# A reordered output projection in a two-block transformer kernel: which engine splits its last weight unit, and in what order TensorE takes the first two

**Profiler page.** How to read it: one execution, slowest core, us unless ns; L and a number is a source line. 1 busy time by engine, 2 the same in 40 slices (tenths; PEclk the granted TensorE clock), 3 DMA queues, 4 the chain that set the end, 5 groups by cost and what they waited for, 6 DMA issues and landing times.

```text
span 1788.5 us, 25563 instructions
## 1 busy us (share of the span) xinstructions
PE 1752.5 (98%) x9906; PEld 1504.7 (84%) x9911; DVE 1185.2 (66%) x1590; ACT 917.2 (51%) x1239; POOL 278.5 (16%) x153
## 2 busy tenths in 40 slices
PE   8999999999999999999999999999999999999999
PEld 7757888899897788878888988888888889888887
DVE  5767756778677776576666774666676667746665
ACT  4554444555455444455445855544554458655443
POOL 3000300376241040000000641000000006410000
PEclk9999999999999999999999999999999999999999
DMA  9314655554502576536555432655555655326552
GB/s 299 110 56 157 212 188 189 156 179 154 205 1 71 159 232 208 188 118 204 192 191 176 155 118 82 215 190 192 167 190 189 193 180 165 119 76 216 192 192 100
DMA packets 203966, 293.96 MB, mean 164 GB/s; under 512 B 6426, under 2 KB 169728, under 8 KB 203888
## 3 DMA queue, kind: packets, MB, share of 16 engines
q1 hardware_dynamic: 200768, 285.62, 49.1%
q0 software_dynamic: 2688, 6.47, 1.4%
q10 hardware_dynamic: 432, 0.79, 0.1%
HBM read 291.81 MB, written 1.05 MB: 164 GB/s over the span
## 4 chain that ended last, share of the span: by engine, by line
PE 91%; DVE 5%; ACT 2%; issue 1%; POOL 1%; DMA 0%; SPq 0%; ACTq 0%; DVEq 0%
PE acc L1941 29%; PE pg L1941 13%; PE pg L2009 13%; PE pg L2013 12%; PE pg L2012 6%; PE pg L2010 6%; PE pg L2526 1%; PE acc L2438 1%; PE pg L2234 1%; DVE w_lo L1311 1%; ACT w_hi L815 1%; PE pg L2422 1%; PE pg L2424 1%; DVE stats L1366 1%; PE pg L2055 1%
## 5 line engine op out<-in xcount | busy, mean ns | idle before, releaser
L1311 DVE TENSOR_TENSOR w_lo<-w_raw,w_hi 128x2048 fp32r<-128x2048 f32 x233 | 543.7, 2334 | 171.1 <-ACT w_hi L815 170.9
L815 ACT CAST w_hi<-w_raw 128x2048 fp32r<-128x2048 f32 x270 | 515.7, 1910 | 63.4 <-PE pg L1941 23.2
L1941 PE MATMUL acc<-w_hi,op 128*128 128x512 f32 x1600 | 518.9, 394 | 1.7 <-issue 1.7
L2009 PE MATMUL pg<-op,w_hi 128*128 128x512 f32 x960 | 382.6, 399 | 7.2 <-DVE op L1329 4.0
L2013 PE MATMUL pg<-op,w_hi 128*128 128x512 f32 x960 | 380.1, 396 | 0.0
L1941 PEld LDWEIGHTS acc<-w_hi,op 128*128 128x128 f32 x1600 | 302.2, 189 | 67.7 <-issue 8.0
L1941 PE MATMUL acc<-w_lo,op 128*128 128x512 f32 x800 | 313.0, 391 | 0.0
L717 POOL TENSOR_TENSOR w_lo<-w_raw,w_hi 128x2048 fp32r<-128x2048 f32 x37 | 170.5, 4615 | 723.6 <-DVE w_lo L1311 625.6
L2012 PE MATMUL pg<-op,w_lo 128*128 128x256 f32 x960 | 267.6, 279 | 0.0
L2010 PE MATMUL pg<-op,w_lo 128*128 128x256 f32 x960 | 266.6, 278 | 0.0
L1941 PE MATMUL pg<-op,w_hi 128*128 128x256 f32 x1200 | 226.4, 286 | 3.4 <-DVE op L1337 1.2
(11 more groups left out here) (329 smaller groups left out, 1789.5 us busy)
## 6 DMA issues: line engine op xcount, KB each, us to landing
w_raw<-in_mlp_w SPq DMA_DIRECT2D x64, 1024.0 KB, 5.4
w_raw<-in_ffn_w_gate SPq DMA_DIRECT2D x44, 1024.0 KB, 5.3
w_raw<-in_ffn_w_up SPq DMA_DIRECT2D x44, 1024.0 KB, 5.3
w_raw<-in_ffn_w_down SPq DMA_DIRECT2D x44, 1024.0 KB, 4.9
w_raw<-in_ssm_w_in SPq DMA_DIRECT2D x24, 1024.0 KB, 5.4
w_raw<-in_w_in SPq DMA_DIRECT2D x20, 1024.0 KB, 5.1
w_raw<-in_attn_w_in SPq DMA_DIRECT2D x9, 1024.0 KB, 9.6
w_raw<-in_ssm_w_out SPq DMA_DIRECT2D x8, 1024.0 KB, 4.8
```

Of the source, the lines that this page charges most:

```text
L815: act.copy(w_hi[:, u % RING, :], w_raw[:, u % RING, :]).then_inc(hi_ready, 1)
L1311: dve.tensor_tensor(w_lo[:, s, :], w_raw[:, s, :], w_hi[:, s, :].bitcast(F32), ALU.subtract) \
L1941: ins = pe.matmul(psum, l, r, start=first and i == 0, stop=last and i == 2)
L2009: pe.matmul(bank, hi, joined, start=k == 0, stop=False)
```

**Timings so far.**

- median of 3 runs: 1790.4 us (1790.4 to 1791.1)
- profiled execution: 1790.4 us, span 1788.5 us
- TensorE matmul (PE): 1752.5 us busy, 98%
- VectorE (DVE): 1185.2 us, 66%
- ScalarE (ACT): 917.2 us, 51%
- GpSimd (POOL): 278.5 us, 16%
- chain that ended last: PE 91%, DVE 5%, ACT 2%, issue 1%, POOL 1%
- mean granted TensorE clock: 0.995

**Reference program.**

```python
def second_block(x, ...):
    for l in range(DEPTH):                       # DEPTH = 2
        x = x + 0.5 * swiglu(rms_norm(x, ffn1_norm[l]), ...)
        h = rms_norm(x, mix_norm[l])
        a, g, q, k, v = jnp.split(h @ w_in[l], splits, axis=-1)
        conv_out = conv_module(a, g, conv_w[l], conv_b[l], conv_norm[l])
        # u = a*sigmoid(g); causal depthwise conv, 31 taps; y = conv + b
        # conv_out = silu(rms_norm(y, conv_norm)), 512 channels
        ...
        # a = p[:, :, 0] - lam * p[:, :, 1]      differential attention
        diff_out = diff_attention(q, k, v, rel_bias, lam, lam_init, subln_norm[l])
        x = x + jnp.concatenate([conv_out, diff_out], axis=-1) @ w_out[l]
        x = x + 0.5 * swiglu(rms_norm(x, ffn2_norm[l]), ...)
```

**Patch.** In both layers the low part of the output projection's fourth unit is made by GpSimd instead of VectorE. ScalarE's cast of that unit no longer stands between the two halves of the convolution's normalization but behind them. TensorE takes four pieces (twelve matmuls) of the second output unit ahead of the spread of the deviation, and the second four pieces of the first unit behind it. The multiplication by `nlam` in the attention's mix takes another instruction form, with a broadcast operand in place of a second scalar.

```diff
--- before.py
+++ after.py
@@ -174,7 +174,7 @@
 
 def by_pool(u):
 
-    return U_SSM + 2 <= u < U_SSM + 17 or any(U_MIX[l] + 2 <= u < U_MIX_OUT[l] + OUT_UNITS - 1 for l in range(DEPTH))
+    return U_SSM + 2 <= u < U_SSM + 17 or any(U_MIX[l] + 2 <= u < U_MIX_OUT[l] + OUT_UNITS for l in range(DEPTH))
 
 
 
@@ -797,7 +797,7 @@
                 pool.tensor_tensor(rbias[:, h, :], rbias[:, h, :], blk_const("causal"), ALU.add) \
                     .then_inc(bias_ready, 1)
             for l in range(DEPTH):
-                for u in range(U_MIX[l] + 2, U_MIX_OUT[l] + OUT_UNITS - 1):
+                for u in range(U_MIX[l] + 2, U_MIX_OUT[l] + OUT_UNITS):
                     split(u)
 
 
@@ -1287,10 +1287,8 @@
                     if c % 2 == 1:
                         link(ins)
                         act.copy(op_hi[:, 7 + c:9 + c, :], c32[:, c - 1:c + 1, :]).then_inc(c_hi, 1)
-                    if c == 1:
-                        split(U_MIX_OUT[l] + 3)
                 link(act.activation(part[:, 0:1], lnb[:, 0:1], ACT.Sqrt))
-                for n in range(2, OUT_UNITS):
+                for n in range(1, OUT_UNITS):
                     split(U_MIX_OUT[l] + n + 2)
                 turn_columns(f"ffn2_{l}", COL["ffn2"] + 8 * l, 4 * (5 + 3 * l))
                 swiglu(U_FFN[2 * l + 1], HG_FFN[2 * l + 1])
@@ -1836,8 +1834,10 @@
                         dve.wait_ge(mixT_done, k - 1)
                     b0, b1 = (2 * h) % 4, (2 * h + 1) % 4
                     for a, z, qt in ((0, P, 0), (P, 384, 1)):
-                        link.mark(dve.tensor_scalar(mixed[:, a:z], prob2[:, b1, a:z], r2[:, 2 * h + 1, qt:qt + 1],
-                                                    nlam[:, l:l + 1], ALU.mult, ALU.mult))
+                        link.mark(dve.scalar_tensor_tensor(out=mixed[:, a:z], in0=prob2[:, b1, a:z],
+                                                           scalar=r2[:, 2 * h + 1, qt:qt + 1],
+                                                           in1=nlam[:, l:l + 1].broadcast_to([P, z - a]),
+                                                           op0=ALU.mult, op1=ALU.mult))
                     for a, z, qt in ((0, P, 0), (P, 384, 1)):
                         link.all_but(1 - qt)
                         ins = dve.scalar_tensor_tensor(out=pmix[:, k % 2, a:z], in0=prob2[:, b0, a:z],
@@ -2626,19 +2626,21 @@
                         ins = pe.matmul(pg[:, 1, t:t + 1], osq[:, c, t * P:(t + 1) * P], ones_m,
                                         start=c == 0, stop=c == 3)
                 ins.then_inc(csum, 1)
-
-                pe.wait_ge(cconv, 3 * l + 3)
-                for i in (2, 3, 6, 7):
-                    ins = output_part(u, 12, i, True, False)
-                ins.then_inc(unit_done, 1)
                 take(u + 1)
                 pe.wait_ge(o2_ready, 2 * l + 2)
+                for i in (0, 1, 4, 5):
+                    output_part(u + 1, 14, i, False, False)
                 pe.wait_ge(crstd, l + 1)
                 for t in range(TT):
                     ins = pe.matmul(pg[:, 1, T + t * P:T + (t + 1) * P], cdev[:, t:t + 1].broadcast_to([P, P]),
                                     ident[:, :], start=True, stop=True)
                 ins.then_inc(cspread, 1)
-                for i in range(8):
+
+                pe.wait_ge(cconv, 3 * l + 3)
+                for i in (2, 3, 6, 7):
+                    ins = output_part(u, 12, i, True, False)
+                ins.then_inc(unit_done, 1)
+                for i in (2, 3, 6, 7):
                     ins = output_part(u + 1, 14, i, False, False)
                 ins.then_inc(unit_done, 1)
                 for n in range(2, OUT_UNITS):
```

**Estimate beforehand.** TensorE was taken as the bound (98% busy). Exchange and new instruction form counted zero; the fourth unit's split cost 1.4 to 1.5 us per layer, twice: +3.0 us, 1793.4 us, range 1792.0 to 1797.2.

**Outcome.** New time over old: 1.0135, so slower.

The changed kernel takes 1814.0 us (median of 4 runs, 1812.5 to 1815.5) against 1790.4 us (1787.4 to 1791.1): 1.0135 times the time before, 95% interval 1.0117 to 1.0152, so 23.6 us slower. The profiled execution took 1812.0 us, its span 1810.2 us.

The account below looks back on a forecast made before the run.

Parts of the forecast that it names:

- the sixteen changed instructions: VectorE's multiplication by `nlam` in its new form: sixteen instructions of about 0.5 us that TensorE doesn't wait for, zero.
- a clock drop: At the new gap ahead of the last output unit: another 2.3 us per layer, 1798.0 us; slower overall had 0.42.
- The price of the last unit's split: Fourth output unit: GpSimd's split takes 4.52 us after the later cast, until 1101.8; TensorE waits about 1.1 us.
- The 0.3 us: Behind the last unit: part of a 0.65 us delay of the residual sums that may reach the next feed-forward.
- 3.0 had been summed: Whole change: 1.4 to 1.5 us per layer from the fourth unit's split, twice, +3.0 us.
- The exchange of matmuls on TensorE: Output projection: twelve matmuls of the second unit ahead of twelve of the first, operands ready by then, zero.

**Why the prediction was wrong.**

**The main cause.** The forecast was 1793.4 us, 3.0 us more than before; the changed kernel took 1814.0 us, 23.6 us more. The new form of the multiplication by `nlam` reads two tensors from SBUF, the attention weights and the broadcast factor, where the old one read one tensor and two per-partition scalars. Where such an instruction of VectorE met a running split of GpSimd, it lasted until just after that split's end. Two of the four pairs in each layer, one pair for each head, fall into GpSimd's splits and take 7.3 and 4.1 us instead of 0.86; ScalarE's exponentials, the transpositions and the product with the values come late, and TensorE stands still for 3.55 and 3.3 us in the first layer, 3.55 and 3.17 in the second. With the new form alone in the kernel of before the time was 1809.3 us, 1.16% more (1.00 to 1.31%); with the same form and the factor in PSUM it was 1790.2 us, 0.00% more (-0.09 to 0.10%). Most of the loss of 1.35% is this one operand.

**The step that failed.** The prediction said that the sixteen changed instructions took about 0.5 us each, that TensorE doesn't wait for them, and so put them at zero. Both halves are true of the kernel before and of no use for the one after. The price was taken over from the old form, without a look at where the new one's second operand lies, and TensorE's not waiting was taken to hold whatever the instructions cost. The runs show two pairs of 7.3 and 4.1 us in each layer in its place, and 20 us more for the kernel with this form alone. The trace of before held what was needed, in GpSimd's and VectorE's timelines of the first layer:

```profile
1044.88 9.17 POOL L717 TENSOR_TENSOR w_lo<-w_raw,w_hi 128x2048 fp32r<-128x2048 f32 x2 [10.49 <-ACT w_hi L815]
```

```profile
1045.61 0.74 DVE L1822 SCALAR_TENSOR_TENSOR arena<-pg,arena 128x128 f32<-128x128 f32 x2
...
1047.12 0.86 DVE L1839 TENSOR_SCALAR acc<-arena 128x128 f32<-128x128 f32 x2
1047.89 0.73 DVE L1843 SCALAR_TENSOR_TENSOR arena<-arena,acc 128x128 f32<-128x128 f32 x2
...
1049.11 1.01 DVE L1792 SCALAR_TENSOR_TENSOR acc<-arena,pcol,acc 128x256 f32<-128x256 f32 x2
```

VectorE works undisturbed inside a split here, and every instruction with two large operands has one of them in PSUM (`pg`, `acc`); `mixed` itself lies there. The old multiplication had a single tensor operand, in SBUF (`arena`). Reading a changed instruction's operands by where they lie, beside what GpSimd does in that stretch, would have shown that the new one is the first of its kind in it. And the same trace had the price, in the first block: the subtraction at L1448 has both inputs in SBUF, and two of its 76 ran into additions of GpSimd and took 2.89 and 2.88 us, each until 0.5 to 0.6 us after the addition's end, where the median is 0.69. First the summary of L1448 (count; minimum, median and maximum in ns), then one of the two and the addition beside it:

```profile
L1448 DVE TENSOR_TENSOR op<-h,op x76: 691/693/2892, 160.6 to 1776.7; 128x512 fp32r<-128x512 f32 x76
```

```profile
193.03 2.89 DVE L1448 TENSOR_TENSOR op<-h,op 128x512 fp32r<-128x512 f32 x1
```

```profile
190.92 4.44 POOL L734 TENSOR_TENSOR X<-X,bias_row 128x1024 f32<-128x1024 f32 x1
```

The Trainium skill states the mechanism, in "SBUF — State Buffer", section "Who interferes with whom": "A DVE instruction with two SBUF inputs contends with a GpSimd instruction that reads SBUF, not with one that only writes it: its second input comes through the shared read interface." The runs agree: 7.26 and 4.06 us with both inputs in SBUF, 0.75 us with one of them in PSUM, GpSimd's split running in each case.

**What the gaps cost beyond themselves.** In the first layer the two gaps add 6.7 us, and the stretch of the attention in which they lie became 11.3 us longer; in the second layer it became 11.3 us longer too. The granted clock fell at each of the two gaps of over 3 us (0.50 of 2.4 GHz, so 1.2 GHz, in the window behind the first, a mean of 0.59 in the one behind the second), and the work between and after them took 4.5 us more. The prediction had named a clock drop as the way to a slower end, but behind the gap ahead of the output projection's last unit, where none came. Some of the loss came back: beside the sixteen one-column matmuls, where the clock falls in the kernel before, it fell for a shorter time in the first layer and not at all in the second, which gave back 3.3 us in the two layers of the profiles. Why, no run here shows; with the new form alone it didn't fall there in either layer.

**What held.** The price of the last unit's split was right: GpSimd takes 4.59 us where VectorE took 2.28, behind a later cast, and TensorE waits 1.16 and 1.15 us in the two layers; 1.1 had been worked out. The 0.3 us that were added because VectorE and ScalarE might not catch up wholly didn't come: from the first turn of the residual sums to the next feed-forward's wait it was 2.81 us before (1104.87 to 1107.68) and 2.81 after (1115.47 to 1118.28). The clock didn't fall at this gap (1.00 in the window around it). With the old multiplication put back into the changed kernel the time was 1791.6 us, 0.12% over that of before (0.03 to 0.21%), so about 2 us for the two layers where 3.0 had been summed. The exchange of matmuls on TensorE, put at zero, measured 0.9993 (0.9984 to 1.0002) by itself. The two parts, 1.16% for the new form alone and 0.12% for the rest, make 1.28% of the 1.35%, within their intervals.

**What stays open.** In this multiplication a second operand from SBUF that isn't a broadcast wasn't tried; that such operands wait as well is shown only by the subtraction in the first block of the kernel before (2.89 us instead of 0.69). And that the clock falls less beside the one-column matmuls once it has fallen in the attention is seen in two kernels, without a run that says why.

**What to carry to other kernels.**

Price a changed VectorE instruction by where its tensor operands lie and by what GpSimd does at that moment, not by its elements: two SBUF operands beside a long GpSimd instruction cost the rest of that instruction here, and the next instruction of the pair cost the whole of the next split. Moving one of the two to PSUM took the cost away (1790.2 us against 1809.3). An engine that is 66% busy has no slack for this when the next link of a dependent chain waits for it; look for the chain (here minimum, exponential, transposition) and how far TensorE runs ahead of it. And a gap on TensorE of some 3 us is worth more than its length, since the work behind it ran at half the clock here.

**What the runs showed of the hardware that was not expected.**

- A VectorE instruction of 0.4 to 0.5 us with both tensor inputs in SBUF lasted up to 4.82 us in the records (the longest of the sixteen) while GpSimd's splits ran. GpSimd hardly slowed down: its two splits took 9.21 us beside it and 9.17 before. In this order of starting, all the waiting was VectorE's. The same page of the Trainium skill says so of the shared port pair (section "SBUF: two separate sides"): whichever starts first has it for the whole instruction, and the other blocks. The trace agrees, with the splits begun 2.25 and 1.04 us ahead of the pairs. The other order can be read in the first block of the kernel before: a multiplication of GpSimd that began while a split of VectorE ran took 4.34 us, the one before it 2.41.
- The wait is inside the instruction's own time, not in the idle time before it: the trace lists no wait ahead of the pair, only a mean that is several times that of its twins. It shows by the spread of the durations (360, 489 and 4816 ns as minimum, median and maximum), not in a list of waits.
- At gaps of 3.55 and 3.3 us on TensorE the granted clock fell to 0.50 (means of 0.50 to 0.61 in the windows behind them); at the gap of 1.16 us it stayed at 1.00.
